# Context slabs of a hybrid decoder step: high and low parts made one slab ahead of their use, in place of two

### What does this kernel compute?

```python
proj = jnp.einsum('bsd,de->bse', h, w_in)          # h is the normalised input
q_f, k_f, v_f, f_logit, q_d, k_d, v_d = jnp.split(proj, IN_SPLITS, axis=-1)
o_fox = fox_attend(...)                            # paged cache, forget bias
o_dil = dilated attention of 3 groups, merged by their softmax denominators
gates = jax.nn.sigmoid(jnp.einsum('bsd,de->bse', h, w_gate) + b_gate)
y_fox = jnp.einsum('bse,ed->bsd', o_fox, w_o_fox)
y_dil = jnp.einsum('bse,ed->bsd', o_dil, w_o_dil)
m = jnp.einsum('bse,ed->bsd', g_fox * y_fox + g_dil * y_dil, w_out)
x = x + rmsnorm(m, g_post_mix)
x = x + rmsnorm(swiglu(rmsnorm(x, g_pre_ffn), w_gate_up, w_down), g_post_ffn)
```

### What was edited?

ScalarE's and VectorE's loops call `split` for slab s + 1 at step s, not for slab s + 2. The work is the same, with the same buffers, semaphores and order of slabs. On both engines the two halves of a heavy slab h now stand behind JOBS[h-2], where they stood behind JOBS[h-3].

```diff
@@ ScalarE's loop
                 for kind, n in (JOBS[s - 1] if s else []) + PRE[s]:
                     if kind in work_of:
                         work_of[kind](n)
 
-                if s + 2 < SLABS:
-                    split(s + 2)
+                if s + 1 < SLABS:
+                    split(s + 1)
```

### What does the profiler show before the change?

How to read it: one execution, slowest core, us unless ns; L and a number is a source line. 1 busy time by engine, 2 the same in 40 slices (tenths; PEclk the granted TensorE clock), 3 DMA queues, 4 the chain that set the end, 5 groups by cost and what they waited for, 6 DMA issues and landing times.

```text
span 958.7 us, 10592 instructions; the slowest of 8 cores (951.6 to 958.7 us)
## 1 busy us (share of the span) xinstructions
PE 736.5 (77%) x4506; PEld 330.7 (34%) x4506; DVE 204.5 (21%) x312; ACT 165.9 (17%) x274; POOL 68.9 (7%) x90
## 2 busy tenths in 40 slices
PE   1799999789969899879879796656666666666664
PEld 0156576556656566454112121111111111111110
DVE  4633224233324423121111211111101001000001
ACT  3232122122222321110311210000000000000010
POOL 2020013100000211000220000000000000000000
PEclk9899999989979999977877779999999999999999
DMA  8999799998799999999999999999999999999994
GB/s 275 342 317 276 234 287 287 296 307 301 215 327 328 334 334 346 335 327 323 335 347 340 340 342 335 344 336 345 334 338 350 337 345 337 342 339 344 344 339 162
DMA packets 48564, 306.03 MB, mean 319 GB/s; under 512 B 6623, under 2 KB 7119, under 8 KB 15631
## 3 DMA queue, kind: packets, MB, share of 16 engines
q1 hardware_dynamic: 38644, 269.76, 83.9%
q0 software_dynamic: 7264, 24.61, 8.5%
q10 hardware_dynamic: 2610, 11.00, 3.2%
HBM read 297.39 MB, written 12.13 MB: 323 GB/s over the span
## 4 chain that ended last, share of the span: by engine, by line
DMA 64%; PE 31%; SPq 2%; issue 1%; ACT 1%; DVE 1%; ACTq 0%; DVEq 0%; POOLq 0%
DMA raw<-in_w 60%; PE ps L867 9%; PE ps L847 4%; PE ps L849 4%; PE ps L848 4%; PE ps L864 3%; DMA kv<-in_cache_fox_v,idx 2%; PE ps L959 1%; DMA out_win_k<-kv 1%; PE ps L1060 1%; PE ps L963 1%; PE ps L982 1%; ACT hi L1195 1%; SPq L648 1%; PE ps L979 0%
## 5 line engine op out<-in xcount | busy, mean ns | idle before, releaser
L867 PE MATMUL ps<-raw,m_st 128*40 128x512 f32 x832 | 212.8, 641 | 92.8 <-DMA raw<-in_w 91.5
L867 PE MATMUL ps<-raw,h_own 128*40 128x512 f32 x480 | 124.8, 651 | 18.2 <-DMA raw<-in_w 18.2
L867 PEld LDWEIGHTS ps<-raw,m_st 128*40 128x40 f32 x832 | 48.4, 122 | 246.3 <-DMA raw<-in_w 122.8
L847 PE MATMUL ps<-h_ctx_hi,hi 128*128 128x264 f32 x384 | 114.5, 298 | 11.3 <-DVE lo L1494 11.2
L867 PE MATMUL ps<-raw,hid_st 128*40 128x512 f32 x352 | 84.4, 599 | 45.8 <-DMA raw<-in_w 45.7
L849 PE MATMUL ps<-h_ctx_hi,lo 128*128 128x264 f32 x384 | 111.7, 291 | 0.0
L848 PE MATMUL ps<-h_ctx_lo,hi 128*128 128x264 f32 x384 | 111.6, 291 | 0.0
L847 PEld LDWEIGHTS ps<-h_ctx_hi,hi 128*128 128x128 f32 x384 | 75.2, 196 | 16.4 <-DVE lo L1494 10.1
L1494 DVE TENSOR_TENSOR lo<-raw,hi 128x1024 fp32r<-128x1024 f32 x48 | 56.6, 1220 | 112.1 <-ACT hi L1195 112.0
L848 PEld LDWEIGHTS ps<-h_ctx_lo,hi 128*128 128x128 f32 x384 | 75.5, 197 | 0.0
L849 PEld LDWEIGHTS ps<-h_ctx_hi,lo 128*128 128x128 f32 x384 | 75.1, 196 | 0.0
(11 more groups left out here) (286 smaller groups left out, 536.2 us busy)
## 6 DMA issues: line engine op xcount, KB each, us to landing
raw<-in_w SPq DMA_DIRECT2D x252, 1024.0 KB, 32.2
kv<-in_win_k POOLq DMA_DIRECT2D x6, 512.0 KB, 9.7
kv<-in_win_v POOLq DMA_DIRECT2D x6, 512.0 KB, 12.2
out_win_k<-kv ACTq DMA_DIRECT2D x6, 448.0 KB, 5.8
out_win_v<-kv ACTq DMA_DIRECT2D x6, 448.0 KB, 14.5
x_ctx<-in_x_ctx SPq DMA_DIRECT2D x2, 1056.0 KB, 15.0
out_win_k<-in_win_k ACTq DMA_DIRECT2D x4, 512.0 KB, 9.5
out_win_v<-in_win_v ACTq DMA_DIRECT2D x4, 512.0 KB, 8.2
```

The costliest lines, as they stand in the source:

```text
L847: mm(out, w_hi[:, i, c], h_ctx_hi[:, k, :], start=k == 0, stop=False)
L867: ins = mm(ps[LO * i:LO * i + N, b_, :], st[:, k, :], w[:, 2 * u + i, :], start=k < k0 + 2, stop=k >= k1 - 2)
```

### How fast was the old version?

| what | value |
|---|---|
| median of the runs | 963.5 us |
| profiled execution, time / span of its slowest core | 960.54 / 958.7 us |
| spans of the 8 cores | 951.6 to 958.7 us |
| TensorE matmul busy | 736.5 us (77%) |
| VectorE, ScalarE, GpSimd busy | 204.5, 165.9, 68.9 us |
| HBM read, rate over the span | 297.39 MB, 323 GB/s |
| chain that ended last | DMA 64%, TensorE 31%, ScalarE 1%, VectorE 1% |

### Faster or slower?

About level: a run takes 0.49% less time than it did.

The changed kernel takes 958.25 us (median of 33 runs, 955.53 us at best), the kernel before 962.12 us in as many runs beside it (959.36 at best). The ratio is 0.9951, with a 95% interval of 0.9937 to 0.9965: 0.5% faster, 4.7 us of 963.5. A few runs of each kernel lie near 980 us; the ratio leaves them out.

A forecast was written before the change was run, and what follows sets the result against it. Slab transfers were taken to bound the kernel over most of the span, taking turns with TensorE up to about slab 84. The sum was 963.5 - 7 (recovered DMA time) + 1 (later conversions) = 957.5 us, range 947 to 968.

The forecast's parts named there:

- The main cause: ScalarE's conversion awaiting a heavy slab's transfer delays its PSUM eviction, idling TensorE 8.2 us before a key turn; the change ends this.
- What TensorE gets back: TensorE's time freed at the hold-ups: 6 us at one, about as much at the qd_pad wait, 12 to 18 us in all.
- What reaches the end: Of 10.5 us in which DMA lacked work because ring buffers were freed late, about two thirds, 7 us, is recovered.
- The later conversions: Heavy slabs are ready later, mostly just hidden by a light slab; where JOBS[h-2] has a long VectorE chain, 1 us in all.
- The strongest way to the other side: Hiding margin fails at most of 24 heavy slabs, 1 us lost at each: about 980 us; slower by over 1% given 0.13.

### Why was the prediction right?

The prediction was 957.5 us (947 to 968), 6 us below the kernel before; 958.25 us was measured, with a gain of 4.7 us by the ratio of 0.9951. The mechanism was right; that the number is so near is in part luck, as one term was too large and the share of it that reaches the end was taken without a reason.

**The main cause** is as predicted: with the conversion two slabs ahead, ScalarE waited for a heavy slab's transfer before it evicted a panel that TensorE had turned, and TensorE, which needs the PSUM bank for the next key turn, idled up to 8.1 us though its own work was there. (At slab 35 that panel was a key panel, kT_own, and not a query panel as the prediction has it; at slab 52 it was a query panel.) One ahead, the eviction comes first: TensorE's waits on the evictions of qd_pad and kT_own fall from 17.0 us (8.9 and 8.1) to 1.1 and 0.5 us on core 1, and the kernel gains 4.7 us. With VectorE's conversion alone moved, the same waits stay at 11.3 and 7.6 us; with all heavy slabs but the three of these hold-ups (29, 35 and 52) moved, they stay at 8.2 and 8.0 us and nothing is gained (963.36 against 962.32 us).

The page "TensorE: Matmul & The Clock Gate" of the Trainium skill, in its section "Architectural detail: the array is 16× 32×32, not 1× 128×128", says that the queues of ScalarE and VectorE are strict FIFOs. The trace agrees: in the kernel before, the eviction of kT_own, its input ready at about 186.9 us, ran at 194.56, straight behind the `hi` that stood ahead of it.

**What TensorE gets back** was put at 12 to 18 us: 6 us at slab 35, as much at slab 52, and a few more. The starts of the heavy slabs show 1.9 us at slab 29, 4.7 more up to slab 35 (a lead of 0.9 at slab 32 becomes 5.6) and 4.2 from slab 49 to slab 52, 10.8 us in all (1.9, 4.9 and 3.0 in a second profile of the changed kernel). The term was too large. At slab 35 on core 1 the slab's `hi` started at 195.49 and not at 192.65 us, as its transfer landed later, and that took the difference.

**What reaches the end** was put at 7 us, two thirds of the 10.5 us in which the transfers lacked work between 200 and 300 us; the two thirds had no source. Of these, 4.5 us were filled (DMA share 0.92 to 0.97 and 0.87 to 0.91 on core 1), and 5.0 of 8.7 us on the mean of the 8 cores.

**The later conversions** were given 1 us of cost, and nothing speaks against it: with only the 21 slabs without such a hold-up moved, the kernel took 1.0 us longer by the median and 0.4 us by the mean span of the cores, neither clear of the noise (ratio 0.9993 to 1.0037).

**What the sum lacked** are two effects.
- Part of the lead is given back to another chain. The first gathers of cached values wait for stores that hold their buffers; TensorE's wait for the first gather grew from 1.5 to 3.7 us on core 1, the light slab behind it took 3.64 in place of 1.92 us at a granted clock of 0.50, and the lead fell from 7.8 us at slab 55 to 4.4 us at slab 60. With these stores cut to a few values in both kernels the lead stayed (10.6 and 10.7 us), and the change was worth 9.9 us by the fastest runs (few runs, on another chip). The page "DMA: Bandwidth & Descriptors" of the Trainium skill, section "Issuing engines are not separate DMA queues", says that transfers of all issuing engines share the same 16 DMA engines and interleave. The trace fits: ScalarE's store of about 448 KB took 10.5 us from issue, in a stretch (288.0 to 298.5 us) with a DMA share of 0.99.
- The other slabs count after all. With only the three slabs of the visible hold-ups moved, the kernel gained 1.8 of 4.5 us (mean span of the cores) and a new hold-up appeared at slab 41, where it lost 2 us of its lead: a wait of ScalarE of 7.17 us for a transfer again kept a key turn's evictions back. Most of these 2 us were made up by slab 52, so this hold-up isn't shown to be what the rest of the gain hangs on. The visible waits told where the gain starts, not all that has to be moved to have it.

**The strongest way to the other side**, 1 us lost at most of the heavy slabs, didn't come. TensorE does wait longer for `lo` (18.2 us in all, 11.2 before on the same core), but the new waits stand at slabs 32, 35 and 38 (3.2, 2.1 and 0.9 us), and at each of them ScalarE too had waited for the slab's transfer (6.2, 2.4 and 4.0 us): TensorE waits there for the transfers, as it did before for the eviction.

What stays open: one profile per kernel gives the slab starts, and two profiles of the changed kernel differ by 1.8 us at slab 83, and at the last load by 2.7; how the gain with all slabs but 35 and 52 moved (ratio 0.9959, on a slower chip) splits between slab 29 and chance isn't shown; nor is it shown why moving the three slabs alone gives only part.

### What carries over to other kernels?

An engine that prepares data ahead of use and also evicts for another engine should wait for a transfer only after the evictions that are already due: each slab of extra lead puts the wait in front of more of them. Look for it as an idle stretch of the consumer that ends with a short eviction just behind a long wait of the evicting engine for a DMA. Such a hold-up can turn up at the next place when it is freed at some only, and here the order changed everywhere gained more than at the three visible places; then look for the next chain (here, stores that hold gather buffers), as it decides how much of the lead is kept.

### What did the runs show of the hardware?

The kernel before took 962 us in two of the comparisons and 976 us in the two others, which ran on other chips: 1.4% apart, about three times the effect under study; only ratios on one chip could be read. One profile, of the kernel with slabs 35 and 52 alone one ahead, had a mean granted clock of 0.81 on six cores from 100 to 250 us, on core 3 with TensorE busy 98.5 of the 100 us from 100 to 200, where another kernel on the same chip had 1.00 from 100 to 175 us on the same core; its products on a light slab that is multiplied with two sets of rows took 0.70 to 0.72 us, 0.59 to 0.62 in the kernel before. So a lower granted clock isn't always the mark of an idle engine before it. Idle time did go with one too: the 8.1 us of idle TensorE before a key turn were followed by a granted clock of 0.50, the 1.2 GHz level, for 5.5 us, and the light slab in it took 3.64 us, against 1.92 at 1.00.
